# Two schedules in a four-layer transformer kernel: plain products instead of transposes in the norms, and a new order in the sliding-window stage

### What is the reference?

```python
def layer_norm(x, g, b):
    mu = jnp.mean(x32, axis=-1, keepdims=True)
    var = jnp.mean(jnp.square(x32 - mu), axis=-1, keepdims=True)
    y = (x32 - mu) * lax.rsqrt(var + LN_EPS) * g + b

def swa_sink_attention(h, w_in, sinks, w_out, rel_bias):      # 16 query heads, 2 key heads, blocks of 128
    q, k, v = jnp.split(h @ w_in, [Hq * d, Hq * d + Hk * d], axis=-1)
    ...
    kb = jnp.concatenate([prev_block(k), k], axis=2)
    vb = jnp.concatenate([prev_block(v), v], axis=2)
    s = jnp.einsum('bnqhgd,bnkhd->bnhgqk', q, kb)
    ...
    s = jnp.where(mask[None, :, None, None], s + bias, -jnp.inf)
    m = jnp.maximum(jnp.max(s, axis=-1, keepdims=True), sink)
    e = jnp.exp(s - m)
    a = e / (jnp.sum(e, axis=-1, keepdims=True) + jnp.exp(sink - m))
    o = jnp.einsum('bnhgqk,bnkhd->bnqhgd', a, vb).reshape(B, S, Hq * d)
    return o @ w_out
```

### Which lines change?

In `spread` the transposes become plain matrix products with the identity. In the window stage TensorE begins two chunks earlier with the steps, spreads the chunks differently over them (none in step 12, then two output chunks a step), and puts each value product behind the next transpose. ScalarE copies both transposed blocks before `hi`, and evacuates the next group's queries one iteration later; VectorE's split of three weight slabs moves one iteration later as well.

```diff
-                        last = nc.tensor.transpose(mix[:, bank, t * P:(t + 1) * P], small[:, c + t:c + t + 1].broadcast_to([P, P]), ident[:, :])
+                        last = nc.tensor.matmul(mix[:, bank, t * P:(t + 1) * P], small[:, c + t:c + t + 1].broadcast_to([P, P]), ident[:, :],
+                                                start=True, stop=True, skip_group_check=True)
@@ TensorE, sw_mixer
-                for c in range(10):
-                    chunk(c // 8, c % 8)
+                for c in range(8):
+                    chunk(0, c)
...
                 def fill(k, i):
-                    c = 2 * k + i + 2
-                    if c < 24:
-                        chunk(c // 8 + 1, c % 8)
-                    else:
-                        out_chunks(layer, (c - 24) * 12 // 16, (c - 23) * 12 // 16)
-
-                late = None
+                    if k < 12:
+                        chunk(k // 4 + 1, 2 * (k % 4) + i)
+                    elif k >= 13:
+                        out_chunks(layer, 2 * (k - 13) + i, 2 * (k - 13) + i + 1)
+
+                before = None
                 for k in range(16 + 3):
                     fill(k, 0)
-                    if late:
-                        values(*late)
-                        late = None
                     if k < 16:
                         scores(k)
-                    if 2 <= k < 18:
-                        transposes(k - 2, 0)
+                    for kb in range(sw_blocks((k - 2) % 4) if 2 <= k < 18 else 0):
+                        transposes(k - 2, kb)
+                        if before:
+                            values(*before)
+                        before = (k - 2, kb)
+                        if kb == 0:
+                            fill(k, 1)
+                    if not 2 <= k < 18:
                         fill(k, 1)
-                        if sw_blocks((k - 2) % 4) == 2:
-                            transposes(k - 2, 1)
-                            values(k - 2, 0)
-                            late = k - 2, 1
-                        else:
-                            values(k - 2, 0)
-                    else:
-                        fill(k, 1)
+                values(*before)
@@ ScalarE, sw_mixer
                 for k in range(16 + 4):
+                    if k < 16 and k % 4 == 0 and k:
+                        evac(k // 4)
                     if 2 <= k < 18:
-                        at_copy(sw_q_index(k - 2, 0))
+                        for b in range(sw_blocks((k - 2) % 4)):
+                            at_copy(sw_q_index(k - 2, b))
                     if 3 <= k < 19:
                         hi(k - 3)
-                    if 2 <= k < 18 and sw_blocks((k - 2) % 4) == 2:
-                        at_copy(sw_q_index(k - 2, 1))
-                    if k < 12 and k % 4 == 3:
-                        evac(k // 4 + 1)
                     if k < 16:
                         exps(k)
@@ VectorE, sw_mixer
-                    if k < 12 and k % 4 == 3:
-                        low_parts(s0 + 1 + k // 4 + 3)
+                    if k < 16 and k % 4 == 0 and k:
+                        low_parts(s0 + 1 + k // 4 + 2)
```

### What does the profiler show before the change?

How to read it: one execution, slowest core, us unless ns; L and a number is a source line. 1 busy time by engine, 2 the same in 40 slices (tenths; PEclk the granted TensorE clock), 3 DMA queues, 4 the chain that set the end, 5 groups by cost and what they waited for, 6 DMA issues and landing times.

```text
span 3728.8 us, 44419 instructions
## 1 busy us (share of the span) xinstructions
PE 3587.6 (96%) x18618; PEld 3030.5 (81%) x18618; DVE 1835.4 (49%) x2281; ACT 941.7 (25%) x1662; POOL 845.9 (23%) x374
## 2 busy tenths in 40 slices
PE   8989999999999999989999998999989999999998
PEld 6778888798888888678888876888878887788887
DVE  4555334646463346563335555553464436554434
ACT  3552001312230013541113265210141214221102
POOL 2113222311032223122223211322231111212221
PEclk9999999999999999999999999999999999999999
DMA  5312222211122222212222221222222222222222
GB/s 187 102 57 91 96 97 91 91 68 57 58 73 102 94 98 91 71 53 102 100 98 83 107 80 57 83 101 96 85 80 84 75 91 79 102 80 102 92 100 79
DMA packets 57279, 329.58 MB, mean 88 GB/s; under 512 B 5579, under 2 KB 12235, under 8 KB 20348
## 3 DMA queue, kind: packets, MB, share of 16 engines
q1 hardware_dynamic: 44604, 303.79, 22.7%
q10 hardware_dynamic: 12480, 22.96, 1.8%
HBM read 323.96 MB, written 8.80 MB: 89 GB/s over the span
## 4 chain that ended last, share of the span: by engine, by line
PE 87%; DVE 8%; ACT 4%; issue 1%; DMA 1%; POOL 0%; ACTq 0%; DVEq 0%
PE proj L441 23%; PE proj L443 23%; PE proj L442 23%; PE proj L539 2%; PE proj L540 2%; PE proj L541 2%; DVE s L1707 2%; PE proj L474 1%; PE proj L475 1%; PE proj L476 1%; DVE wlo L1601 1%; PE mix L706 1%; PE mix L612 1%; PE mix L517 1%; PE mix L638 1%; ACT xh L1080 1%
## 5 line engine op out<-in xcount | busy, mean ns | idle before, releaser
L419 POOL TENSOR_SCALAR whi<-raw 128x2048 fp32r<-128x2048 f32 x286 | 742.9, 2598 | 2600.5 <-DMA raw<-in_stream 2600.3
L441 PE MATMUL proj<-gh,whi 128*128 128x512 f32 x1968 | 784.5, 399 | 14.3 <-ACT gh L1032 10.5
L443 PE MATMUL proj<-gh,wlo 128*128 128x512 f32 x1968 | 769.5, 391 | 0.0
L442 PE MATMUL proj<-gl,whi 128*128 128x512 f32 x1968 | 768.5, 391 | 0.0
L1601 DVE TENSOR_TENSOR wlo<-raw,whi 128x2048 fp32r<-128x2048 f32 x286 | 700.7, 2451 | 92.1 <-POOL whi L419 80.7
L441 PE MATMUL proj<-xh,whi 128*128 128x512 f32 x1760 | 697.3, 396 | 19.6 <-DVE wlo L1601 12.1
L442 PE MATMUL proj<-xl,whi 128*128 128x512 f32 x1760 | 690.7, 392 | 0.0
L443 PE MATMUL proj<-xh,wlo 128*128 128x512 f32 x1760 | 690.4, 392 | 0.0
L441 PEld LDWEIGHTS proj<-gh,whi 128*128 128x128 f32 x1968 | 371.2, 189 | 106.3 <-issue 16.2
L443 PEld LDWEIGHTS proj<-gh,wlo 128*128 128x128 f32 x1968 | 370.8, 188 | 79.0
L442 PEld LDWEIGHTS proj<-gl,whi 128*128 128x128 f32 x1968 | 371.3, 189 | 76.8 <-issue 2.2
(11 more groups left out here) (295 smaller groups left out, 4446.0 us busy)
## 6 DMA issues: line engine op xcount, KB each, us to landing
raw<-in_stream SPq DMA_DIRECT2D x286, 1024.0 KB, 4.8
da_b<-bias_da ACTq DMA_DIRECT2D x16, 512.0 KB, 3.4
bias_da<-bias_rows ACTq DMA_DIRECT2D x8, 512.0 KB, 8.9
h<-in_x ACTq DMA_DIRECT2D x4, 512.0 KB, 9.0
bias_sw<-bias_table ACTq DMA_DIRECT2D x1, 2048.0 KB, 9.9
pf<-in_p ACTq DMA_DIRECT2D x4, 512.0 KB, 5.5
sw_b<-bias_sw ACTq DMA_DIRECT2D x4, 512.0 KB, 3.7
out_features<-fin SPq DMA_DIRECT2D x8, 256.0 KB, 2.4
```

Source lines behind the costliest of these rows:

```text
L419: nc.gpsimd.tensor_scalar(whi[:, n % RING], raw[:, n % RING], 1.0, 0.0, ALU.mult, ALU.add).then_inc(hi_done, 1)
L441: nc.tensor.matmul(out, wh, ah, start=first, stop=False, skip_group_check=check)
L442: nc.tensor.matmul(out, wh, al, start=False, stop=False, skip_group_check=check)
L443: return nc.tensor.matmul(out, wl, ah, start=False, stop=last, skip_group_check=check)
```

### How fast was the old version?

| | |
|---|---|
| median of three runs | 3721.45 us (3718.67 to 3730.59) |
| the profiled execution's own time | 3730.59 us |
| its span, first to last instruction | 3728.8 us |
| TensorE (PE) busy | 3587.6 us, 96% |
| VectorE (DVE) busy | 1835.4 us, 49% |
| ScalarE (ACT) busy | 941.7 us, 25% |
| GpSimd (POOL) busy | 845.9 us, 23% |
| chain that ended last | PE 87%, DVE 8%, ACT 4% |

### What was predicted before the run?

The prediction took TensorE, busy for 96% of the span, to bound both changed places. It added 7 us (spreads), 5 us (output copy) and 4 us (queries' copy and last value product): 16 us, to 3738 us, range 3724 to 3750.

### What happened to the run time?

Run time went up by 0.69%.

The changed kernel took 3751.14 us (median; 3747.91 to 3753.13) against 3722.16 us of the kernel before (3718.67 to 3730.59). The ratio is 1.0069, with a 95% interval of 1.0057 to 1.0082: it became slower by about 0.7%. The ratio makes that some 26 us; the two medians, of four executions each, lie 29 us apart. The direction was forecast; of the size, 16 us were forecast, and the median lies 1 us above the forecast's upper bound of 3750 us.

A forecast was written before the change was run, and what follows sets the result against it.

The forecast's parts named there:

- the output copy: Window stage: first value product of each of 12 two-block steps waits about 1.0 us for ScalarE's output copy; 12 us, 5 kept.
- the credit for earlier scores: Window stage: waits for VectorE partly replaced, earlier scores give back 0.6 us a step; so 5 of 12 us kept.
- the way in which the change could have been faster: Window stage and norms: VectorE's chain starts earlier, 7 us of waits vanish, spreads hide in norm waits; 3715 us; faster 0.09.
- The queries' copy: Window stage: next queries' evacuation moves behind four exponentials; about 1.5 us three times, 4 us with the last value product.
- The spreads: Spread transposes become plain products: 76 more TensorE instructions at 0.11 us, 8 us, counted as 7 us slower.

### Why the direction was right and the size too small

**The main cause.** The change made the kernel slower by some 26 us (ratio 1.0069; the medians, 3722.16 and 3751.14 us, lie 29 us apart), mostly because two of ScalarE's copies that release TensorE moved behind work that they do not depend on. The copy of a step's output now stands behind a copy that waits for the next step's second transpose; the copy of the next group's queries now stands behind the exponentials. TensorE waits 12.6 us in twelve places for the first and 7.4 us in three places for the second, where it had waited for neither. With both copies put back and everything else of the change kept, the kernel took 3731.28 us, a ratio of 1.0020: about 18 of the 26 us were gone. ScalarE's new list put alone into the kernel before took 3737.57 us against 3724.33, so that by itself it makes 13 us, half of the loss; together with the new order of TensorE and VectorE it makes more, as the queries are then waited for 7.4 instead of 4.7 us. Both directions were tried, and both point to ScalarE's order.

**What was predicted of the output copy, and held.** The prediction said that the first value product of each of twelve two-block steps would wait about 1.0 us, 12 us in all. The trace shows twelve waits of 1.05 us, 12.6 us.

**The step that failed: the credit for earlier scores.** Against those 12 us I set 7: waits for VectorE's scores that the new wait would replace, and 0.6 us a step because TensorE's new order brings the scores forward. The first part held: those waits fell from 6.0 to 0.6 us, and to 1.9 us with ScalarE's new list alone in the kernel before. The second part is not there: with TensorE's new order kept and ScalarE's list put back, TensorE waited 5.8 us for VectorE's scores, nearly the 6.0 us of before. The last value product of a step (0.58 us) stood ahead of the scores and now stands behind the next transpose, but it is still TensorE's work within the same step: it was moved, not removed. That the credit came out at 5.4 us, near my 7, is luck. The same run answers the way in which the change could have been faster: the earlier scores did not make the waits for VectorE vanish. (They were 6.0 us; I counted 7 there.)

**The queries' copy, too small by half.** I gave the three waits 1.5 us each, 4 us with the end of the stage. They were 1.96, 1.95 and 3.53 us. The longest is at step 12, where the change puts no projection chunk on TensorE; with ScalarE's new list alone in the kernel before, where that step has its chunk, the third wait was 1.52 us. The last value product at the very end did bring a wait of 1.5 us for the last output part, but a wait of 1.5 us for a weight slab's low part, at 1578 us in the kernel before, went at the same time.

**What I did not price: TensorE's clock.** Of the 19.0 us that the stage lost, 14.5 us are idle time. The other 4.5 us are TensorE's instructions, which took 4.1 us longer, and 0.45 us of the longer spread at the stage's start; my sum had nothing for the first of these. The rows of the whole stage behind that spread, for the kernel before, the changed one, the one with only the output copy put back and the one with only the queries' copy put back (length, TensorE's busy time; the granted clock is the third number from the end):

```profile
1431.88:1640.05 208.17, 198.02 (x1069) 149.77 (x1068) 125.28 (x291) 93.51 (x248) 35.34 (x17) 0.99 0.21 75
1429.84:1656.55 226.71, 202.08 (x1068) 151.06 (x1067) 125.87 (x291) 93.23 (x248) 34.35 (x17) 0.98 0.19 69
1427.87:1652.59 224.72, 207.37 (x1069) 154.58 (x1067) 125.90 (x291) 93.83 (x248) 34.80 (x17) 0.95 0.20 70
1430.17:1648.07 217.90, 199.10 (x1068) 149.58 (x1067) 124.28 (x291) 92.89 (x248) 36.27 (x17) 1.00 0.21 72
```

The same instructions took from 198.0 to 207.4 us, longest at the lowest clock. So putting only the output copy back removed 12.6 us of waits and shortened the stage by 2.0 us: 3.4 us came back as waits for the queries, which TensorE now reached earlier, 1.8 us as waits for VectorE's scores, and 5.3 us as slower instructions. Putting only the queries' copy back removed 6.8 us of waits and shortened the stage by 8.8 us, 3.0 us of it by faster instructions.

**The spreads, too large.** I gave 7 us to the 76 additional instructions. Each group of four did grow from 0.60 to 1.05 us, and 16 groups of four and 6 of two make some 8 us of work. The products alone cost 3 us (3727.26 against 3724.65 us; the ratio's interval, 1.0001 to 1.0019, reaches from 0.4 to 7 us). The rest does not show as hidden in waits: in the two traces TensorE is idle for 141 us with the products alone and for 141 us without, and it is busy for 3583.0 against 3587.6 us in spite of its 76 additional instructions. The granted clock was higher with the products: over whole executions 0.983 against 0.981 in the median with this one edit, and 0.982 against 0.979 between the changed kernel and the one with its transposes put back. An estimate from these rows: 0.002 of 3725 us is about 7 us of work won, most of the 8 us. Why the clock is higher with products was not tried. For the transpose itself, the Trainium skill (TensorE: Matmul & The Clock Gate, Part 4: PE-mode transpose) reports about 275 ns for a 128x128 bf16 one inside a kernel. The float32 row here is near it, with a median of 272 ns, but an instruction of the plain product has 275 ns as well: the added work lies in the number of instructions.

**How the sum came so near.** The window stage was priced at 9 us and lost 19.0 us between the traces, 24 us by the medians when it was changed alone (3748.49 against 3724.65); the spreads were priced at 7 us and cost about 3. The two errors stand against each other, and that is luck.

**What stays open.** With ScalarE's order put back the stage still takes 3.9 us more than before: 2.4 us of it are longer instructions, 0.45 us the first spread, and the rest idle time, with one new wait of 1.2 us for VectorE's row maximum. Which part of TensorE's or VectorE's new order makes them was not tried. Nor is it shown where the window change alone loses the 4 us by which its medians exceed its stage.

### What carries over to other kernels?

When a copy that frees another engine's bank is moved in an engine's list, read what stands ahead of it now: each entry there adds its own wait to the copy, and ScalarE's idle time ahead of the second copy (2.01 us in the step shown) became TensorE's twelve waits, though ScalarE was busy for only 25% of the span. An instruction that changes its place on the bounding engine is no gain until something leaves that engine's list. And a wait is not worth its length: the twelve for the output copy made 12.6 us, and taking them alone away gave 4 us by the medians; the three for the queries made 7.4 us and gave 13; both together gave 20. What a wait sets off behind it, the next wait or a lower clock, has to be counted with it.

### What did the runs show of the hardware that I had not expected?

TensorE's granted clock fell from its higher level (2.4 GHz) to the lower (1.2 GHz) after some of the new waits, in a kernel whose TensorE is busy for 96% of the span. The first score product after a wait, in the kernel with only the output copy put back:

```profile
1522.19 1.23 PE L797 MATMUL mix<-sw_k,sw_q 64*128 64x128 f32 x8 [3.07 <-ACT sw_q L1267]
```

The same eight instructions took 0.72 us in the changed kernel at 1524.16, after a wait of 1.96 us that did not lower the clock; another of 1.95 us, at 1553, was followed by the lower one. With the window stage changed alone the three waits for the queries are as long as in the changed kernel (1.96, 1.95 and 3.53 us), and the lower clock followed all three; in the kernel before it followed a wait of 1.55 us at 1578. So these waits do not fix the clock by their length alone. Stretches of 30 us in the window stage (length, busy us by engine, then the granted clock as the third number from the end), first of that kernel with the output copy back, then of the one with the queries' copy back:

```profile
1506.00:1536.00 30.00, 26.68 (x136) 17.71 (x134) 15.01 (x58) 15.41 (x50) 1.90 (x1) 0.89 0.15 52
1536.00:1566.00 30.00, 26.38 (x133) 17.10 (x130) 16.20 (x61) 16.03 (x52) 1.90 (x1) 0.89 0.16 54
1566.00:1596.00 30.00, 25.25 (x134) 15.73 (x133) 16.74 (x64) 16.91 (x53) 1.90 (x1) 0.89 0.10 36
```

```profile
1506.00:1536.00 30.00, 26.80 (x150) 17.78 (x149) 17.43 (x70) 16.02 (x55) 3.75 (x2) 1.00 0.15 53
1536.00:1566.00 30.00, 26.84 (x153) 17.44 (x152) 17.74 (x65) 18.28 (x61) 1.90 (x1) 1.00 0.15 54
1566.00:1596.00 30.00, 25.20 (x143) 15.99 (x141) 19.32 (x75) 18.86 (x60) 1.90 (x1) 1.00 0.10 36
```

Three long waits, of 3.07 to 4.7 us, come with 0.89 in all three stretches; twelve short ones of 1.05 us come with 1.00. An estimate from these rows: a mean of 0.89 over 30 us is 6.6 us at half the clock, 3.3 us of work lost in each stretch, about 10 us in all. Over the whole stage TensorE's instructions took 207.4 us in the first kernel and 199.1 us in the second, 8.3 us apart. That is why twelve waits of 1.05 us and three of about 3.6 us are not worth the same by their sums.
